# Prompt probabilities scaled on ScalarE and transposed with the identity, two more weight slots, and gate and up transposed together

### What is the reference?

```python
# attention of the prompt, per head
p = softmax(concat([s_sel, s_own]), axis=-1)
out = p @ v
# ConvFFN: D_MODEL 2048, D_FF 5632, CONV_W 3
gt = h @ w_gate
ext = concatenate([conv_hist, gt], axis=1)
c = conv_b
for j in range(CONV_W):
    c = c + ext[:, j:j + L] * conv_w[j]
f = gelu(c) * (h @ w_up)
return f @ w_down
```

### Which lines change?

Four things change. (1) The prompt's probabilities: VectorE inverts the row sum in place, ScalarE multiplies the probabilities by it, and TensorE transposes them with the identity, where it used to multiply them by a diagonal matrix of the inverted sums. (2) Two more slots take weights, one where the queries lay and one where the rope tables and the causal mask lay in the constants; 33 slots become 35. (3) The transpositions of a chunk's gate and up are both made after pair 2 of down c-1 (for chunk 0: of gate 1); before, gate was transposed after pair 1 of up c and up after pair 1 of down c-1. (4) GELU, the product and its split move from that stage to the next one (gate c+1). The first and the last chunk have places of their own. Tiles move within SBUF to make room; this is left out below.

```diff
+        w_slots["q", 0] = q_slot[:, :]
+        w_slots["tables", 0] = cst[:, C_ROPE:C_ROPE + 2 * NB]
...
-        def up_done_at(stage, c):
+        def transposed_at(stage, c):
 
             if stage == "down" and c < NCH - 1:
                 return c + 1
             return 0 if (stage, c) == ("gate", 1) else None
 
-        def late_by(up):
-
-            return 2 if up == 0 else 0
+        def activated_at(stage, c):
+
+            if stage == "gate" and c >= 2:
+                return c - 1
+            return {("up", 1): 0, ("down", NCH - 2): NCH - 1}.get((stage, c))
...
+        joins["q", 0] = P_MIX + 2 * (NH - 3) + 2
+        joins["tables", 0] = P_MIX + 2 * (NH - 3) + 3
...
-                elif group == "kT":
+                elif group in ("kT", "q"):
                     sp.wait_ge(*complete[("s", NH - 1)])
+                elif group == "tables":
+                    sp.wait_ge(masked, NH)
...
                     for t in range(4):
-                        mm = pe.matmul(out[:, t * ROWS:(t + 1) * ROWS], prob[:, h % 2, t * P:(t + 1) * P], inv_sum[:, h % 2],
-                                       start=True, stop=True)
+                        mm = pe.transpose(out[:, t * ROWS:(t + 1) * ROWS], prob[:, h % 2, t * P:(t + 1) * P], ident[0:ROWS, 0:ROWS])
...
-                    if stage == "up" and i == (3 if c == 0 else 1):
-                        pe.wait_ge(g_evicted, c + 1)
+                    if (stage, c, i) == ("up", NCH - 1, 1):
+                        pe.wait_ge(g_evicted, NCH)
                         transpose_chunk(("gT", c), g_sb[:, c % 2])
-                    if i == 1:
-                        up = up_done_at(stage, c)
-                        if up is not None:
-                            pe.wait_ge(u_ffn_evicted, up + 1)
-                            transpose_chunk(("uT", up), u_sb[:, :])
+                    up = transposed_at(stage, c)
+                    if up is not None and i == 2:
+                        if up < NCH - 1:
+                            pe.wait_ge(g_evicted, up + 1)
+                            transpose_chunk(("gT", up), g_sb[:, up % 2])
+                        pe.wait_ge(u_ffn_evicted, up + 1)
+                        transpose_chunk(("uT", up), u_sb[:, :])
...
+            def scale_head(h):
+                act.wait_ge(inv_ready, h + 1)
+                act.activation(prob[:, h % 2], prob[:, h % 2], ACT.Copy, scale=col[:, 2 + h % 2:3 + h % 2]).then_inc(prob_ready, 1)
...
+            scale_head(0)
...
                 split_hi(P_MIX + 2 * h + 1 + RING)
+                if h + 1 < NH:
+                    scale_head(h + 1)
...
-                    if stage == "up" and i == (4 if c == 0 else 2):
+                    up = transposed_at(stage, c)
+                    if up is not None and up < NCH - 1 and i == 3:
+                        evict_transposed_gate(up)
+                    if (stage, c, i) == ("up", NCH - 1, 2):
                         evict_transposed_gate(c)
-                    up = up_done_at(stage, c)
-                    if up is not None and i == 1 + late_by(up):
+                    up = activated_at(stage, c)
+                    if up is not None and i == 2:
                         gelu(up)
-                    if up is not None and i == 3 + late_by(up):
+                    if up is not None and i == 4:
                         split_f(up)
...
-            def scale_head(h):
+            def invert_sum(h):
 
                 z = h % 2
                 dve.wait_ge(exp_done, h + 1)
-                dve.reciprocal(col[:, 9:10], col[:, 2 + z:3 + z])
-                dve.drain()
-                dve.tensor_scalar(inv_sum[:, z], ident[0:ROWS, 0:ROWS], col[:, 9:10], None, ALU.mult)
-                dve.drain().then_inc(prob_ready, 1)
+                dve.reciprocal(col[:, 2 + z:3 + z], col[:, 2 + z:3 + z])
+                dve.drain().then_inc(inv_ready, 1)
...
-                    up = up_done_at(stage, c)
-                    if up is not None and i == 2 + late_by(up):
+                    up = activated_at(stage, c)
+                    if up is not None and i == 3:
                         gate_times_up(up)
-                    if up is not None and i == 4 + late_by(up):
+                    if up is not None and i == 5:
                         split_f_lo(up)
```

More of the change, by code:

```diff
@@ L104 @@
 C_ALL = C_STACK + HC
+assert C_CONV - C_ROPE >= 2 * NB
 def ffn_stages():
@@ L162, in build @@
         probT = at("probT", [P, 2, 4 * ROWS], h_base, 1024)
-        inv_sum = at("inv_sum", [ROWS, 2, ROWS], h_base, 1584)
         x_res = at("x_res", [ROWS, D], h_base, 0)
@@ L172, in build @@
         h2_lo = at("h2_lo", [P, KT, ROWS], h_base, 5248, F32R)
-        ext = at("ext", [P, CT, 2 + ROWS], h_base, 6368)
-        f_lo = at("f_lo", [P, 2, CT, ROWS], h_base, 6656, F32R)
-        assert 6656 + 2 * CT * ROWS <= H_OWN * 2 * XC
+        ext = at("ext", [P, CT, 2 + ROWS], h_base, 1584)
+        f_lo = at("f_lo", [P, 2, CT, ROWS], h_base, 6368, F32R)
+        conv = at("conv", [P, CT, ROWS], h_base, 6928)
+        assert 6928 + CT * ROWS <= H_OWN * 2 * XC
         dec_x = sb("dec_x", [P, KT, DL])
@@ L215, in build @@
         qT = sb("qT", [P, NH, ROWS])
-        conv, f_buf = at("conv", [P, CT, ROWS], q_base, 0), at("f_buf", [P, CT, ROWS], q_base, CT * ROWS)
+        f_buf = at("f_buf", [P, CT, ROWS], q_base, 0)
         q_blk = sb("q_blk", [P, NH * (HC + DL)])
         kT_new = sb("kT_new", [P, NH * DL])
+        rope_a = sb("rope_a", [P, HEADS_PER, 32])
+        rope_b = sb("rope_b", [P, HEADS_PER, 32])
+        sb("q_rest", [P, CT * ROWS + 2 * NB - (nc.sbuf_base - q_base) // 4])
+        q_slot = at("q_slot", [P, 2 * NB], q_base, CT * ROWS)
         p_base = nc.sbuf_base
@@ L221, in build @@
         u_sb = at("u_sb", [ROWS, NB], p_base, 0)
-        rope_a = sb("rope_a", [P, HEADS_PER, 32])
-        rope_b = sb("rope_b", [P, HEADS_PER, 32])
         ones = sb("ones", [P, 1])
@@ L270, in build @@
         dT_ready, pool_hi, pool_ready = sem("dT_ready"), sem("pool_hi"), sem("pool_ready")
-        masked, exp_done, prob_ready, probT_ready = (sem(n) for n in ("masked", "exp_done", "prob_ready", "probT_ready"))
+        masked, exp_done, inv_ready, prob_ready, probT_ready = (sem(n) for n in (
+            "masked", "exp_done", "inv_ready", "prob_ready", "probT_ready"))
         head_hi, head_ready = sem("head_hi"), sem("head_ready")
@@ L1260, in _ @@
                     evict_new(5)
-                    scale_head(0)
+                    invert_sum(0)
                 if i == 7 and IN_CHUNKS[c] in "kv":
@@ L1306, in _ @@
                 if h + 1 < NH:
-                    scale_head(h + 1)
+                    invert_sum(h + 1)
                 split_lo(P_MIX + 2 * h + 1 + RING)
```

### What did one profiled run look like?

The page is one execution under the profiler, slowest core; times in us unless marked ns, Lnnn a source line. Parts: engine busy times, 40 slices in busy tenths (PEclk is TensorE's granted clock), DMA queues, the critical chain, the costliest instruction groups (busy, mean ns, idle before and its releaser), DMA issues.

```text
span 756.3 us, 10070 instructions; the slowest of 8 cores (750.0 to 756.3 us)
## 1 busy us (share of the span) xinstructions
PE 725.4 (96%) x3604; PEld 472.4 (62%) x3604; DVE 552.4 (73%) x600; ACT 471.2 (62%) x597; POOL 172.1 (23%) x165
## 2 busy tenths in 40 slices
PE   5999999999999999998899999999999999999995
PEld 4677776877766667774455566665656556665553
DVE  4944259333572145878899989999898989999896
ACT  6912137433373233677778777787877787787774
POOL 0004218042114200000044140504132240505040
PEclk9999999999999997999999999999999999999999
DMA  8972729499878999799999999999999999999992
GB/s 248 321 191 70 223 86 288 150 294 340 219 221 254 334 332 326 227 277 328 337 316 334 326 333 334 327 340 320 333 335 320 336 311 346 319 334 338 316 340 72
DMA packets 59432, 215.43 MB, mean 285 GB/s; under 512 B 7085, under 2 KB 7085, under 8 KB 59046
## 3 DMA queue, kind: packets, MB, share of 16 engines
q1 hardware_dynamic: 53848, 194.49, 79.9%
q0 software_dynamic: 5392, 20.29, 8.5%
q10 hardware_dynamic: 144, 0.02, 0.0%
HBM read 213.43 MB, written 1.34 MB: 284 GB/s over the span
## 4 chain that ended last, share of the span: by engine, by line
PE 78%; DVE 9%; DMA 6%; DVEq 3%; ACT 2%; issue 1%; ACTq 1%; SPq 0%
PE ps L524 23%; PE ps L526 22%; PE ps L525 22%; DVE w_lo L1094 6%; DMA h_reg<-pairs 5%; PE ps L557 2%; ACT w_hi L837 1%; PE ps L689 1%; PE ps L757 1%; PE ps L615 1%; PE ps L646 1%; PE ps L770 1%; DVEq L1382 1%; PE ps L791 1%; DMA w_raw<-pairs 1%
## 5 line engine op out<-in xcount | busy, mean ns | idle before, releaser
L1094 DVE TENSOR_TENSOR w_lo<-w_raw,w_hi 128x1024 fp32r<-128x1024 f32 x143 | 179.5, 1272 | 132.2 <-ACT w_hi L837 128.8
L837 ACT ACTIVATE w_hi<-w_raw 128x1024 fp32r<-128x1024 f32 x143 | 150.3, 1057 | 146.0 <-PE ps L526 141.6
L524 PE MATMUL ps<-w_hi,h_hi 128*70 128x512 f32 x352 | 140.1, 398 | 3.6 <-DVEq L412 2.3
L524 PE MATMUL ps<-w_hi,hT 128*128 128x512 f32 (+1 forms) x320 | 129.2, 404 | 11.2 <-DVE w_lo L1094 11.2
L526 PE MATMUL ps<-w_hi,h_lo 128*70 128x512 f32 x352 | 139.2, 395 | 0.0
L525 PE MATMUL ps<-w_lo,h_hi 128*70 128x512 f32 x352 | 138.7, 394 | 0.0
L526 PE MATMUL ps<-w_hi,hT 128*128 128x512 f32 (+1 forms) x320 | 126.7, 396 | 0.0
L525 PE MATMUL ps<-w_lo,hT 128*128 128x512 f32 (+1 forms) x320 | 126.4, 395 | 0.0
L1094 DVE TENSOR_TENSOR w_lo<-h_reg,w_hi 128x1024 fp32r<-128x1024 f32 x84 | 107.5, 1301 | 14.5 <-ACT w_hi L837 12.9
L837 ACT ACTIVATE w_hi<-h_reg 128x1024 fp32r<-128x1024 f32 x84 | 88.4, 1058 | 25.0 <-PE ps L526 19.6
L1094 DVE TENSOR_TENSOR w_lo<-region_a,w_hi 128x1024 fp32r<-128x1024 f32 x64 | 80.0, 1269 | 6.7 <-ACT w_hi L837 4.9
(11 more groups left out here) (205 smaller groups left out, 875.0 us busy)
## 6 DMA issues: line engine op xcount, KB each, us to landing
w_raw<-pairs SPq DMA_DIRECT2D x143, 512.0 KB, 11.7
h_reg<-pairs SPq DMA_DIRECT2D x84, 512.0 KB, 17.7
region_a<-pairs SPq DMA_DIRECT2D x64, 512.0 KB, 17.9
region_k<-pairs SPq DMA_DIRECT2D x37, 512.0 KB, 16.7
region_v<-pairs SPq DMA_DIRECT2D x32, 512.0 KB, 18.0
region_a<-xT SPq DMA_DIRECT2D x7, 516.0 KB, 15.3
wp<-w_pool POOLq DMA_DIRECT2D x1, 1024.0 KB, 5.8
cst<-consts SPq DMA_DIRECT2D x1, 807.0 KB, 22.5
```

The costliest lines, as they stand in the source:

```text
L524: pe.matmul(out, hi, w[0], start=first, stop=False)
L837: act.activation(w_hi[:, s % RING], slot, ACT.Copy).then_inc(hi_ready, 1)
L1094: dve.tensor_tensor(w_lo[:, s % RING], raw(s), w_hi[:, s % RING].bitcast(F32), ALU.subtract).then_inc(lo_ready, 1)
```

### How long did it take before?

| what | before |
|---|---|
| time, median of 3 runs (lowest to highest) | 759.62 us (758.39 to 759.73) |
| the profiled execution: its time, span of its slowest core | 758.2 us, 756.3 us |
| spans of the 8 cores | 750.0 to 756.3 us |
| busy: TensorE, VectorE, ScalarE, GpSimd | 96%, 73%, 62%, 23% |
| moved by DMA | 215.43 MB, mean 285 GB/s |
| chain that ended last | PE 78%, DVE 9%, DMA 6% |

### What was expected?

The prediction took the weight stream's end, plus an unchanged tail, to bound the kernel. Its terms, 2.9 (transposition) + 0.3 (slots) - 0.6 (scaling) = 2.6 us faster, gave 757.0 us, 753.8 to 759.6 in 8 of 10 cases.

### Faster or slower?

Run time went down by 0.51%.

The changed kernel takes 755.14 us (median) against 759.09 us for the kernel before in the same comparison: ratio 0.9949, 95% interval 0.9936 to 0.9961, so about 3.9 us faster. One of the six executions of the changed kernel took 793.1 us, with a lower granted clock on one die, and is not in the ratio.

The account below looks back on a forecast made before the run.

Parts of the forecast that it names:

- Place and direction: Head loop in the mix stage: plain transposition lets the weight stream saturate and end earlier; 2.6 us faster in sum.
- The size of the transposition: Per head in the mix stage: four diagonal products take 0.84 us, four transpositions 0.46 us, so 0.38 us saved.
- Six heads: Heads ahead of the last scores, which release the key slots: 6 x 0.38 = 2.3 us, about 2.9 with half clock.
- The scaling on ScalarE gives back some tenths per head: Head loop: scaling must fit between split and TensorE's next transposition, nearly without slack; 0.6 us subtracted in the sum.
- The end is when the weight stream ends: Kernel's end: set by the weight stream plus an unchanged tail; TensorE work saved inside the FFN shortens nothing.
- the lead: FFN: weights loaded ahead of TensorE's use; it melts because they arrive more slowly, ending in waits of 20.96 and 17.87 us.

### Why was the prediction right on the cause and wrong on what ends the kernel?

The main cause of the measured 3.9 us is that TensorE transposes the prompt's probabilities in 0.24 us a head instead of 0.85 us. The head loop was bound by TensorE, so a head takes 4.70 us instead of 5.31 us, and the FFN begins 4.5 us earlier (354.9 instead of 359.4 us, mean of the cores). With this part alone the ratio was 0.9927; with it and ten more transpositions a head, which give TensorE its old time back, it was 0.9985 and the FFN began at 359.0 us. A part of the 4.5 us goes with TensorE's clock, which is at 0.50 for some microseconds in the first heads, and not equally long on all cores: the cores with a mean clock of 0.91 from 280 to 300 us gain 3.0 us (357.6 before, 354.6 after), those with 0.83 gain 4.3 us (359.7 and 355.4).

- **Place and direction: right.** The forecast was 757.0 us, 2.6 us faster, from the plain transposition in the head loop; measured 755.14 us, 3.9 us faster. The two slots alone gave 0.9994 and the FFN's new order alone 1.0002, as forecast nothing that can be measured.
- **The size of the transposition: wrong by 0.23 us a head.** I took 0.46 us for four transpositions from a piece of the chain of waits in the FFN, so a saving of 0.38 us. That piece held a wait for VectorE's eviction of up (it ended at 520.21 us, the transposition started at 520.31); without it four take 0.25 us, as the same chain showed elsewhere in the kernel before:

```profile
385.61 0.25 PE ps L791 x4
394.17 0.25 PE ps L791 x4
```

  The saving is 0.61 us in a head that TensorE bounds.
- **Six heads, because they lie ahead of the release of the slots where the keys lay: wrong as a count.** That rested on the weight stream as the only limit. What counts is the begin of the FFN, and all eight heads lie ahead of it: 8 x 0.61 = 4.9 us.
- **The scaling on ScalarE gives back some tenths per head: only at the end.** In the first six heads it fits. In the last two the transposition comes late for it, by some 1.1 us together on the slowest core; the forecast had 0.6 us.
- **The end is when the weight stream ends, and TensorE's work in the FFN only uses up the lead: wrong.** With 11 us of transpositions added to TensorE in the FFN of the changed kernel the time grew by some 7 us. And with two more slots alone ScalarE waited for no weights from 640 us on (six of eight cores), TensorE was busy without a gap on the slowest core, and the time stayed (0.9994). Two limits, the weight stream and TensorE's own path, end the kernel before almost together. What holds of the step is that taking work out alone bought nothing: the new order makes a chunk of the FFN 0.2 us shorter (33.9 instead of 34.1 us), some 2 us in all, and with it alone the ratio was 1.0002 (0.9983 to 1.0021).
- **Why the gain came through although two limits are tied.** The plain transposition moves both: TensorE begins the FFN earlier, and the slots that free up at its pace fill earlier. In one-microsecond windows the DMA share falls below a half at 738.1 us before and at 733.6 us after (mean of the cores, ahead of the stores of the output). Windows at the end on the slowest cores, of the kernel before:

```profile
735.00:740.00 5.00, 5.00 (x23) 3.02 (x22) 4.35 (x5) 4.14 (x6) 0.00 (x0) 1.00 0.82 277
740.00:745.00 5.00, 4.68 (x21) 2.57 (x19) 3.98 (x4) 4.83 (x8) 0.00 (x0) 1.00 0.07 29
```

  and of the kernel after:

```profile
730.00:735.00 5.00, 3.72 (x17) 2.10 (x16) 4.45 (x6) 3.29 (x5) 0.00 (x0) 1.00 0.70 246
735.00:740.00 5.00, 5.00 (x24) 2.86 (x22) 3.32 (x4) 4.89 (x8) 0.00 (x0) 1.00 0.09 34
```

  The DMA share falls away 5 us earlier (0.82 x 5 us after 735, 0.70 x 5 us after 730). Two runs eased one limit alone, the two slots ScalarE's waits for weights and the FFN's order TensorE's path, and gained nothing. So it is luck that a forecast made from the stream alone came near: the same 0.61 us a head also moves the limit that it left out, and the missing heads and the small saving made it too low.
- **Not foreseen: the FFN of the changed kernel takes longer.** From the first product of the FFN to the end of the last split of weights it is 384.3 us before and 386.0 after (mean of the cores, one execution each), so 1.7 of the 4.5 us are lost again; with the plain transposition alone it is 383.3 us, with the FFN's order alone 382.4. The changed kernel waits more for weights (ScalarE 10.6 us from 640 us on in the mean of the cores, 6.3 before, 5.9 with the plain transposition alone). With the transpositions of gate and up made three times, where no core waits for weights there, the stretch is 391.0 us; less the 11 us added it would be 380 us, so as an estimate the wait for weights costs the changed kernel some 6 us there. The kernel before took 759.1 us where the first two of these stretches were measured and 756.2 us where the others were, so the numbers are a hint and no proof.

In the middle of the FFN the trace has 333 GB/s at a DMA share of 1.00. The Trainium skill, "DMA: Bandwidth & Descriptors", section "Where 436 GB/s comes from", puts the limit of HBM for one core at about 358 GB/s; the trace agrees in that this stretch stays below it.

Open: whether the slots and the FFN's order take back part of the gain when all parts are together (0.9949 for all, 0.9927 for the plain transposition alone, intervals overlapping), how much of the changed kernel's end is the stream's and how much TensorE's beyond the estimate above, and why TensorE's clock stays low for a shorter time in the changed kernel.

### What carries over to other kernels?

Before calling one limit the one that ends a kernel, look how far behind the second is: add work to the engine that is thought free, or give the tight resource a little more, and see whether the time follows. Where two limits are tied, as here, a change that eased only one gained nothing and one that eased both gained; so work taken out ahead of the place where they start to run side by side is worth more than work taken out within it. And read the price of an instruction from a row in which it waits for nothing: a piece of the chain can hold a wait as well as the work.

### What was not expected of the hardware?

- A product of 70x128 with a diagonal 70x70 in float32 is two instructions, and four such products kept TensorE 0.85 us; four transpositions of the same tiles took 0.24 us, 3.5 times less.
- A load of 128 rows by 512 floats took nearly as long as one of 128 by 1024 (worked out as some 1.5 us against 1.6): with every fourth load halved so the rate was 293 GB/s instead of 330 GB/s, at a DMA share of 0.99.
- Loads of 64 rows were worse: with every fourth load halved so, the rate fell to 267 to 295 GB/s at a full share (420 to 690 us, by core), and 13 MB less in the stream made the kernel 3.3% slower. The Trainium skill, "DMA: Bandwidth & Descriptors", section "Rules for kernel authors", advises 128 partitions for the most bandwidth; these runs agree.
- TensorE's granted clock fell to 0.50 at 288 to 293 us, the lower of its two levels (1.2 and 2.4 GHz), during or soon after some 4 us of small products (16 of 128x32 and 16 of 4x32, from 285.6 us in the kernel before), in every kernel. How long it stayed there differed between the cores of one run: the mean from 280 to 300 us lay between 0.74 and 0.91 on the cores of the kernel before. In the run with 14 transpositions a head it was as high (0.88 in the mean of the cores) as in the changed kernel (0.83 before), and the gain was all but gone, so the clock is not the main cause of it.
